# Head squares to ScalarE and gate products to VectorE, so that GpSimd only begins gathers

## The diff under test

The block of GpSimd loses its mixer; the squares become a Square activation on ScalarE, the gate product a tensor_tensor on VectorE with the same waits.

```diff
         @block.gpsimd
-            def mixer(s):
-                def squares(hd):
...
-                    nc.gpsimd.tensor_tensor(roots(hd)[0:rows, 0:w], OT[0:rows, hd, 0:w], OT[0:rows, hd, 0:w],
-                                            ALU.mult).then_inc(sems["sq_ready"], 1)
-                def gated(hd):
...
-                    nc.gpsimd.tensor_tensor(OT[0:rows, hd, 0:w], OT[0:rows, hd, 0:w], Z[0:rows, ZGATE[hd], 0:w],
-                                            ALU.mult).then_inc(sems["on_ready"], 1)
...
-            work = Paced(beside(mixer, embedding))
-            work.run(-1)
             for t in range(-max(RU, RV), NTICK):
-                if t >= 0:
-                    work.run(t - 1)
...
         @block.scalar
+                def squares(heads):
+                    for hd in heads:
+                        rows, t, r = 96 if hd < 8 else 128, ORDER.index(hd), roots(hd)
+                        if (t or s) and r is RS:
+                            act.wait_ge(sems["on_scaled"], 10 * s + t)
+                        if 4 <= hd < 8:
+                            wait_emptied(act, "mu", s, hd)
+                        nc.scalar.activation(r[0:rows, 0:w], OT[0:rows, hd, 0:w], ACT.Square) \
+                            .then_inc(sems["sq_ready"], 1)
...
+                    if i:
+                        yield "b", s, i
+                        wait_emptied(act, "o", s, SEQ[i - 1], 1)
+                        squares(heads_before(i))
                     yield "dl", s, i
...
+                yield "t", s
+                wait_emptied(act, "o", s, SEQ[-1], 1)
+                squares(HEADS[SEQ[-1]])
                 yield "tm", s
...
         @block.vector
+                def gated(hd):
+                    rows = 96 if hd < 8 else 128
+                    o = OT[0:rows, hd, 0:w]
+                    dve.wait_ge(sems["on_scaled"], 10 * s + ORDER.index(hd) + 1)
+                    wait_emptied(dve, "g", s, hd)
+                    nc.vector.tensor_tensor(o, o, Z[0:rows, ZGATE[hd], 0:w], ALU.mult).then_inc(sems["on_ready"], 1)
...
+                    for hd in heads_before(i):
+                        yield "cg", s, hd
+                        gated(hd)
                     for h in range(2):
                         for step in STEPS[i + 1][h:h + 1] if i < 5 else []:
...
                 yield "th", s
                 for hd in HEADS[SEQ[-1]]:
                     head_norm(hd)
+                yield "tg", s
+                for hd in HEADS[SEQ[-1]]:
+                    gated(hd)
```

More of the change, by code:

```diff
@@ L996, in _ @@
         def _(pool):
-            def mixer(s):
-                hf = s % 2
-                w = WIDTH[hf]
-                def squares(hd):
[L1002 to L1006, removed]
-                    nc.gpsimd.tensor_tensor(roots(hd)[0:rows, 0:w], OT[0:rows, hd, 0:w], OT[0:rows, hd, 0:w],
-                                            ALU.mult).then_inc(sems["sq_ready"], 1)
-                def gated(hd):
-                    rows = 96 if hd < 8 else 128
-                    pool.wait_ge(sems["on_scaled"], 10 * s + ORDER.index(hd) + 1)
-                    wait_emptied(pool, "g", s, hd)
-                    nc.gpsimd.tensor_tensor(OT[0:rows, hd, 0:w], OT[0:rows, hd, 0:w], Z[0:rows, ZGATE[hd], 0:w],
-                                            ALU.mult).then_inc(sems["on_ready"], 1)
[L1017 to L1035, removed]
             def fetch(ring, table, fetched, places, i):
@@ L1062, in fetch_v @@
                 fetch(GV, vtab, v_fetched, RV, i)
-            pool.wait_ge(sems["consts_loaded"], 64)
-            work = Paced(beside(mixer, embedding))
-            work.run(-1)
             for t in range(-max(RU, RV), NTICK):
-                if t >= 0:
-                    work.run(t - 1)
                 if 0 <= t - 1 + RV - LAG < NROW and late(t - 1 + RV - LAG):
@@ L1075, in _ @@
                     fetch_v(t + RV - LAG)
-            work.run()
         @block.scalar
```

## What the kernel has to compute

```python
def head_rms_norm(o, g):
    return o * lax.rsqrt(jnp.mean(jnp.square(o), axis=-1, keepdims=True) + NORM_EPS) * g[:, None, :]

def head_group_norm(o, g):
    mu = jnp.mean(o, axis=-1, keepdims=True)
    var = jnp.mean(jnp.square(o - mu), axis=-1, keepdims=True)
    return (o - mu) * lax.rsqrt(var + NORM_EPS) * g[:, None, :]

o_gla = merge_heads(head_rms_norm(o_gla, gla_norm)) * jax.nn.silu(gg)
o_ret = merge_heads(head_group_norm(o_ret, ret_norm)) * jax.nn.silu(rg)
o_h   = merge_heads(head_rms_norm(o_h, hgrn_norm)) * jax.nn.silu(hg)
mix   = jnp.concatenate([o_gla, o_ret, o_h], axis=-1) @ w_out
# PEER, for each token: 8 heads x 16 experts, rows of 1024 float32
act = gelu(einsum('thkd,td->thk', u_tab[expert], x))
out = einsum('thk,thkd->td', gate * act, v_tab[expert])
```

## The kernel as it stood

| | before |
|---|---|
| time, median of 3 | 3845.56 us |
| span of the profiled execution | 3851.6 us |
| PE busy | 3243.2 us (84%) |
| DVE busy | 2752.6 us (71%) |
| ACT busy | 959.3 us (25%) |
| POOL busy | 2446.7 us (64%) |
| bytes gathered, and their share of the 16 DMA engines | 1090.65 MB, 75.7% |

### One profiled run, no edit

The page is one execution under the profiler, slowest core; times in us unless marked ns, Lnnn a source line. Parts: engine busy times, 40 slices in busy tenths (PEclk is TensorE's granted clock), DMA queues, the critical chain, the costliest instruction groups (busy, mean ns, idle before and its releaser), DMA issues. The chain is left out here.

```text
span 3851.6 us, 40057 instructions
## 1 busy us (share of the span) xinstructions
PE 3243.2 (84%) x12680; PEld 1885.7 (49%) x12680; DVE 2752.6 (71%) x6292; ACT 959.3 (25%) x1957; POOL 2446.7 (64%) x2164
## 2 busy tenths in 40 slices
PE   8897597899878799788788799999888779786877
PEld 7576364555445366344465256555556335222433
DVE  1636878887688987767678986788768878745443
ACT  2421122333122223223212222233311223112211
POOL 0002455777776656767776654777877677778773
PEclk9778898999989999988789999998999999999999
DMA  5025898999999899988999989999999999999996
GB/s 183 34 77 192 284 334 300 361 351 353 378 378 410 316 346 377 358 310 325 361 365 405 357 293 332 357 344 326 378 367 366 395 353 379 409 370 339 383 397 247
DMA packets 331042, 1269.90 MB, mean 330 GB/s; under 512 B 38336, under 2 KB 39616, under 8 KB 313808
## 3 DMA queue, kind: packets, MB, share of 16 engines
q0 software_dynamic: 299520, 1090.65, 75.7%
q1 hardware_dynamic: 31312, 176.67, 11.9%
HBM read 1259.74 MB, written 7.44 MB: 329 GB/s over the span
## 5 line engine op out<-in xcount | busy, mean ns | idle before, releaser
L854 PE MATMUL Y<-GV,DIAG 128*128 128x512 f32 x3296 | 1694.8, 649 | 396.3 <-DMA GV<-in_vtab,IDX 344.1
L1040 POOL DMA_INDIRECT GU<-in_utab,IDX x1024 | 1178.6, 1151 | 575.5 <-issue 270.0
L1040 POOL DMA_INDIRECT GV<-in_vtab,IDX x1024 | 1167.9, 1140 | 531.6 <-issue 252.4
L1792 DVE SCALAR_TENSOR_TENSOR GU<-GU,X 128x1024 f32<-128x1024 f32 x1024 | 1237.8, 1224 | 335.1 <-DMA GU<-in_utab,IDX 333.4
L854 PEld LDWEIGHTS Y<-GV,DIAG 128*128 128x128 f32 x3296 | 632.5, 204 | 1224.5 <-issue 960.4
L549 PE MATMUL A<-XT,WR 128*128 128x264 f32 (+1 forms) x2496 | 586.1, 392 | 27.7 <-issue 15.4
L549 PEld LDWEIGHTS A<-XT,WR 128*128 128x128 f32 x2496 | 486.7, 196 | 154.9 <-issue 81.6
L1296 ACT ACTIVATE DIAG<-C,WGT 128x128 f32<-128x128 f32 x824 | 298.1, 391 | 511.2 <-PE Y L854 312.7
L1837 DVE SCALAR_TENSOR_TENSOR YS<-GV,WGT,YS 128x1024 f32<-128x1024 f32 x200 | 258.8, 1294 | 44.9 <-DMA GV<-in_vtab,IDX 26.6
L768 PE MATMUL D<-WR,R 96*128 96x256 f32 (+3 forms) x800 | 191.3, 397 | 20.8 <-POOL R L1014 20.8
L768 PEld LDWEIGHTS D<-WR,R 96*128 96x128 f32 (+3 forms) x800 | 142.6, 180 | 77.0 <-POOL R L1014 22.7
(11 more groups left out here) (214 smaller groups left out, 2950.7 us busy)
## 6 DMA issues: line engine op xcount, KB each, us to landing
WR<-in_wstream SPq DMA_DIRECT2D x96, 1024.0 KB, 8.0
WR<-in_wstream SPq DMA_DIRECT2D x36, 1280.0 KB, 9.4
GU<-in_utab,IDX POOLq DMA_INDIRECT x1024, 7.0
GV<-in_vtab,IDX POOLq DMA_INDIRECT x1024, 7.0
R<-in_lnp SPq DMA_DIRECT2D x14, 512.0 KB, 8.9
SS<-in_st_in SPq DMA_DIRECT2D x12, 384.0 KB, 6.3
out_st_s<-SS SPq DMA_DIRECT2D x12, 384.0 KB, 6.7
WR<-in_wstream SPq DMA_DIRECT2D x16, 256.0 KB, 6.9
```

Source lines behind the costliest of these rows:

```text
L854: last = nc.tensor.matmul(Y[0:rows, c], scaled, GV[:, v % RV, c], start=(j == 0), stop=(j == end - 1))
L1040: pool.indirect_dma_start(ring[:, i % places, :], None, table, bass.IndirectOffsetOnAxis(ap=idx, axis=0)).then_inc(fetched[i % places], 16)
L1792: nc.vector.scalar_tensor_tensor(out=u, in0=u, scalar=1.0, in1=X[:, tile_of(g), :], op0=ALU.mult, op1=ALU.mult, accum_out=SCORE[:, g % 2, ...
```

## Measured

New time over old: 0.9911, so faster.

| | before | after |
|---|---|---|
| time, median of 10 runs each, side by side | 3854.38 us | 3822.61 us |
| ratio, with its 95% interval | 1 | 0.9911 [0.9894, 0.9929] |
| span of the profiled execution | 3851.6 us | 3814.7 us |
| POOL busy | 2446.7 us | 2379.7 us |
| DVE busy | 2752.6 us | 2752.5 us |

The ratio is worth 0.0089 x 3854 = 34 us, between 27 and 41. GpSimd lost 67 us of work. ScalarE gained 13 us. VectorE got 40 products more, 17 us, and yet its busy time stayed the same: something else on VectorE shrank by as much.

A forecast was written before the change was run, and what follows sets the result against it. No engine alone bounds the kernel: the ring of gathers ties DMA, VectorE and TensorE together, with GpSimd nearly full. Terms -13 - 7 + 4 + 1 = -15 us gave 3831 us, 8 times in 10 between 3800 and 3862.

The forecast's parts named there:

- GpSimd's list is nearly full: GpSimd beside gathers: two gathers take 2.8 us of each row's 3.3, so each head operation pushes gathers back.
- The rings absorb most: Ring of gathers: 60 head operations beside gathers leave GpSimd, 51 us; a quarter counts, 13 us faster.
- VectorE gains 40 products: VectorE: 30 of 40 new products, 13 us, lie beside gathers; a third counts, 4 us slower.
- The wait before the output projection: Three mixers: TensorE waits 20.5 us for last gated heads; VectorE multiplies behind its own norm; a third, 7 us faster.
- The first mixer: Before any gather: VectorE's waits for the gates' SiLU outweigh the shorter operations by perhaps 1 us, slower.
- The rival: In-order VectorE stalls for gates' SiLU, holding dot products and ring slots: about 3885 us; 0.09 for slower by over 1%.

## Review

### Why the prediction was right in direction and too small

The kernel became 34 us faster (27 to 41), where 15 were forecast. The forecast time, 3831 us, lies only 8 us from the measured 3822.61, and that is in part luck: it was reckoned from 3845.56 us, the median of three runs, and the ten runs before gave 3854.38.

The main cause of the 34 us is that GpSimd's 80 head products are gone as such, whoever waits for them: with 80 spare products of the same kind put back on GpSimd, read by nobody, the kernel took 3848.45 us against 3853.61 us before, ratio 0.9995, so 32 of the 34 us were lost again. Second comes a wait that they caused: with only the last product of each mixer moved to VectorE, the kernel gained 12 us. Against both stands the price of the new products on VectorE, about 11 us (from nothing to some 20) by a run that doubled them and took 3829.89 us. 32 + 12 - 11 = 33 us; but the error of each term is some 10 us, so that this agreement proves little.

- **GpSimd's list is nearly full: two gathers take 2.8 us of the 3.3 us in which an expert row comes.** Right. The 60 operations beside gathers took 49.9 us, where 51 were counted. The price given to this time, a quarter, was near for time alone: with 160 memsets on GpSimd, which read nothing from SBUF, 39 us of them beside gathers, the kernel took 14 us more than the changed one, about a third with a wide error.
- **"The rings absorb most: I count a quarter, 13 us."** The rings are the buffers of gathered rows. This is the term that was too small, since it took pushing gathers back for all that a product on GpSimd costs. Spare products of 62 us cost 32 us where memsets of 51 us cost 14. The term left out is VectorE's: before the change 105 of its operations, beside a GpSimd product, took 15.3 us longer than the same operations elsewhere, one addition of a scaled v row 2.53 us in place of 1.28. With the spare products VectorE's busy time rose from 2752.5 to 2767.8 us, with the memsets it stayed at 2752.3 us. That a held VectorE makes up the whole difference of 18 us (error some 11) is argued from these sums, and the products took GpSimd 11 us longer as well; shown is that products cost more than memsets and that only products hold VectorE.

  The Trainium skill states the mechanism (SBUF — State Buffer, "SBUF: two separate sides"): VectorE and GpSimd share a pair of SBUF ports as an exclusive lock, and a VectorE operation with two SBUF inputs contends for it only against a GpSimd operation that reads SBUF. The traces agree on both conditions: of 18 operations with one of two inputs in PSUM, the memory that TensorE writes, which ran beside products, none grew by over 0.005 us, and 0.3 us in all was lost beside 160 memsets. Operations with two SBUF inputs are not the only ones held: one copy with a single SBUF input took 0.58 us in place of 0.29. Nor does the one that began first simply go through: the addition of 2.53 us had begun 0.22 us ahead of the first product beside it, and where a product began 0.33 us into a dot product both took longer (1.79 us in place of 0.75, 1.53 in place of 1.22).
- **VectorE gains 40 products, a third of 13 us, 4 us.** Perhaps too low as a price for VectorE's time: 17 us more of products cost about 11 us, but 4 lies within the error (from nothing to some 20). In VectorE's busy time nothing of it shows after the change, because the 15.3 us of being held went away at the same time; VectorE was busy for 2752.6 us before and 2752.5 us after. The forecast had one of these two and not the other.
- **The wait before the output projection, a third of 20.5 us, 7 us.** The right place, probably undersized: 12 us (4 to 20) with that product alone moved, and in four profiled executions without the long waits the u gathers gained 17 to 23 us on the kernel before over the three projections. The idle 5.0, 7.1 and 8.4 us of TensorE were only the first link. With them its granted clock fell, to a mean of 0.65 to 0.72 over the stretch against 1.00 after, and at the first of the three its next 12 matmuls took 5.46 us in place of 2.86; VectorE stood behind the late tile (8.46 us at the first of the three), and the next gather behind VectorE (6.50 us). The reason given, a product right behind its own norm, is right too: moved up by one tick within GpSimd's own list, the product gave 10 us without leaving the engine.
- **The first mixer, which runs before any gather, 1 us slower.** Not settled. The first gather began at 341.7 us before and at 338.0 us after, but TensorE's mean granted clock up to there was 0.85 and 0.87 in the two profiles, and 0.88 with only the last product of each mixer moved.
- **The rival: VectorE stalls for the gates' SiLU, 3885 us.** The stall is real: VectorE idled 49.3 us before gate products for ScalarE's SiLU, 38.7 of them beside gathers. It did not make the kernel slower. VectorE's idle time before dot products, for rows not yet landed, went from 333.4 to 297.4 us, which fits a stall that lies mostly where it had stood for a gather anyway; that is read from the sums, not tried.

### What to carry to other kernels

Where an engine's list is nearly full of gathers, as here, keep off it what computes and reads SBUF: count each such operation once for the gathers behind it in the list, and once for the VectorE operations with two SBUF inputs that it holds; in the trace, compare the longest and the median of one VectorE instruction. If a value ends a stage, look at what stands ahead of it in its engine's list before blaming the engine's speed: one number, a tick earlier, gave 10 us here. To price an engine's time, put spare work back that nobody waits for, in the same form as the work in question: memsets in place of products would have shown less than half of it.

### What the hardware showed that was not expected

- A GpSimd product of 0.63 to 0.90 us makes a VectorE operation with two SBUF inputs wait (1.28 to 2.53 us, 1.22 to 1.76 us); a GpSimd memset of 0.32 us does not. Operations with an input in PSUM were not held (18 of them, none by over 0.005 us). The product seems to wait as well: one that began during a dot product took 1.79 us, where the median of its line is 0.75.
- A drain on GpSimd behind gathers is dear: before 59 spare products that each began with one, GpSimd stood 321.7 us, 12.0 us at the longest, and the kernel took 4090.27 us in place of 3848.45 us with semaphore waits instead. It stands until the gathers that GpSimd has begun are through: at none of the 60 spare products beside gathers was a packet of the gather queue under way when the product began, while without drains 2 to 19 packets were at every one.
